# Where the high and low halves of the modulated activations are made, ScalarE or VectorE, in an eight-core hybrid block kernel

## The chip, the cores and the metric

The kernel runs on eight cores of one Trainium2 chip. Cores 0 to 3 are on one die, 4 to 7 on the other. Each core computes 128 of the 1024 tokens of the output and loads all weights itself; the cores exchange nothing. The metric is the device time in microseconds (us) of the slowest core, as the median of several executions.

## The reference

One layer of a streaming encoder (1024 tokens, width 1024, float32). What matters here is its beginning:

```python
mod = c_act @ ada_w[l] + ada_b[l]                      # 1 x 6144
sh1, sc1, g1, sh2, sc2, g2 = jnp.split(mod, 6, axis=-1)
h = rms_norm(x, norm1_w[l]) * (1.0 + sc1) + sh1        # adaLN modulation
z = h @ w_in[l]                                        # all projections
rq, rk, rv, rg, fq, fk, fv, ff, gr, gf = jnp.split(z, offs, axis=-1)
```

Retention (rq, rk, rv, rg), forgetting attention (fq, fk, fv, ff), the gates (gr, gf), the output projection, a SwiGLU feed-forward part and a last RMS norm follow.

## The kernel before

**Numbers as two halves.** A float32 product is made of three fp32r matmuls (`three`, lines 604 to 606): high times high, high times low, low times high. So each operand needs a high half (the value rounded to fp32r, mostly written by ScalarE) and a low half (the value minus its high half, written by VectorE in `lo`, line 1049). Weight pieces of 1024 columns land in `raw`; `hi_part` (ScalarE, line 901) and `lo_piece` (VectorE, line 1049) split them into `parts`, five slots long.

**The start.** `xnT` holds the normed activations transposed: eight slices k of 128 features, each 1152 columns wide (1024 tokens and the core's own 128 again). The modulation factors `amul` (scale) and `modT` (shift) come in four quarters q. For each quarter, VectorE (`mod_steps`, lines 1074 and 1077, five of the eight row blocks of `ada_w`) and GpSimd (lines 534 and 546, the other three row blocks, ten instructions of 128x256 for each quarter) multiply and sum, TensorE adds the sums over the partitions (`mod_sum`, lines 636 and 637) and VectorE finishes them (`mod_finish`, lines 1046 and 1089). A quarter serves two slices. Then for each slice k:

- ScalarE writes `xnT[k] * amul + modT` over `xnT[k]` (line 909) and copies that, rounded, into the high half `hT[:, 0, k]` (line 914). For k = 7 the first of the two is VectorE's (line 1125).
- VectorE subtracts: `hT[:, 1, k] = xnT[k] - hT[:, 0, k]` (`h_low`, through line 1049) and raises `h_lo`.
- TensorE's first job, `rk0` (`first_keys`), waits for `h_lo` slice by slice and does six matmuls with it. Ahead of its slices 1 and 3 it does the sums of quarters 2 and 3.

Each engine runs its own list in order. VectorE's is: steps of quarters 0 and 1, finish 0, piece 0, low half 0, finish 1; steps 2, low halves 1 and 2, finish 2; steps 3, low halves 3 and 4, finish 3; low half 5, line 1125 for slice 7, low halves 6 and 7; then pieces 1 to 5 and the take of `rk0`.

**What hangs on the last sum.** SyncE's queue holds back its load 4 and all later ones until `mod_summed` has reached 4, that is until the sum of quarter 3 is done, and so do GpSimd's loads of the other two thirds of `ada_w`, with its 32 multiplications (line 534, 128x1024) and 28 additions (line 563) behind them. TensorE then needs `rq` (pieces 1 to 4) and `rkB 1` (piece 5).

Of the kernel before, what the change touches and what calls it, by code (L numbers as in the profile page):

```python
# [16 lines left out]
ALU = mybir.AluOpType  # L17
ACT = mybir.ActivationFunctionType
# [5 lines left out]
KT = D // P  # L24
# [19 lines left out]
QUARTERS = 4  # L44
# [196 lines left out]
def hybrid_block(nc, x, x_own, c, ada_w, ada_b, ada_b_rows, norm1_w, w_in, b_f, ret_proj, fox_proj, w_out, norm2_w,  # L241
# [14 lines left out]
    with ctx:  # L256
        def sem(name):
            return ctx.enter_context(nc.semaphore(name))
# [3 lines left out]
        def at(kb, name, shape, dt=F32):  # L262

            with ExitStack() as st:
                if kb:
                    st.enter_context(nc.sbuf_tensor(f"pad{next(pads)}", [P, int(kb * 256)], F32))
                return st.enter_context(nc.sbuf_tensor("b_" + name, shape, dt))

        def f(ap):
            return ap.bitcast(F32)  # L270


        hT = at(0, "hT", [P, 2, KT, SX], F32R)
        xnT = at(36, "xnT", [P, KT, SX])
# [11 lines left out]
        modT, amul = small[:, 64:80], small[:, 80:88]  # L286
# [78 lines left out]
            sem(n) for n in ("cact_made", "eps_made", "ones_made", "sq_made", "root_made", "rstd_made", "xn_made"))  # L365
        xt_turned, xnT_made, acc1_step, acc1p_step, mod_summed, mod_made, amul_made = (
            sem(n) for n in ("xt_turned", "xnT_made", "acc1_step", "acc1p_step", "mod_summed", "mod_made", "amul_made"))
        h_mod, h_last, h_hi, h_lo = sem("h_mod"), sem("h_last"), sem("h_hi"), sem("h_lo")
        acc2_step, acc2_parts, acc2_low, s_mod4 = sem("acc2_step"), sem("acc2_parts"), sem("acc2_low"), sem("s_mod4")

        rq_made, rk_swapped, rk_part, rk_made = (
# [18 lines left out]
        START_UNITS = 2 * (TT + 1)  # L390
# [466 lines left out]
        def _(act):  # L857
# [46 lines left out]

            act.wait_ge(xnT_made, START_UNITS)
            for k in range(KT):
                if k < KT - 1:
                    act.wait_ge(amul_made, k // 2 + 1)
                    act.activation(xnT[:, k, :], xnT[:, k, :], ACT.Identity, scale=amul[:, k:k + 1],
                                   bias=modT[:, k:k + 1]).then_inc(h_mod, 1)  # L910
                    act.wait_ge(h_mod, k + 1)
                else:
                    act.wait_ge(h_last, 1)
                act.activation(hT[:, 0, k, :], xnT[:, k, :], ACT.Copy).then_inc(h_hi, 1)
            act.wait_ge(s_const, 64)

            def ring_ready(job, i=0):
# [3 lines left out]
            for step in steps[1:]:  # L921
# [9 lines left out]
                if step[0] == "forget":  # L931
# [7 lines left out]
                    act.activation(ff_l[:, :], ff_l[:, :], ACT.Ln, bias=1.0).then_inc(ff_ln, 1)  # L939
                    continue  # L940
                _, job, i = step
                kind, j = job
                cols = slice(j * HALF, (j + 1) * HALF)
# [100 lines left out]
        def _(dve):  # L1044
# [3 lines left out]
            def lo(o, value, hi):  # L1048
                return dve.tensor_tensor(o, value, f(hi), ALU.subtract)  # L1049
# [55 lines left out]
            dve.wait_ge(cact_made, 1)  # L1105
            def h_low(k):
                dve.wait_ge(h_hi, k + 1)
                lo(hT[:, 1, k, :], xnT[:, k, :], hT[:, 0, k, :]).then_inc(h_lo, 1)

            mod_steps(0)  # L1110
            mod_steps(1)
            mod_finish(0)
            lo_piece(0)
            h_low(0)
            mod_finish(1)
            for q in range(2, QUARTERS):
                mod_steps(q)
                h_low(2 * q - 3)
                h_low(2 * q - 2)
                mod_finish(q)  # L1120
            h_low(KT - 3)

            dve.wait_ge(xnT_made, START_UNITS)
            dve.wait_ge(amul_made, QUARTERS)
            dve.tensor_scalar(xnT[:, KT - 1, :], xnT[:, KT - 1, :], amul[:, KT - 1:KT], modT[:, KT - 1:KT], ALU.mult,
                              ALU.add).then_inc(h_last, 1)
            h_low(KT - 2)
            h_low(KT - 1)

# [4 lines left out]
            for step in steps[1:]:  # L1134
# [14 lines left out]
                if step[0] == "ada_parts":  # L1149

                    for q in range(4):
                        dve.wait_ge(acc2_parts, q + 1)
                        lo(acc2_lo[:, q * D:(q + 1) * D], acc2[:, q * D:(q + 1) * D],
                           acc2_hi[:, q * D:(q + 1) * D]).then_inc(acc2_low, 1)
                    continue
                _, job, i = step
                kind, j = job
                cols = slice(j * HALF, (j + 1) * HALF)
# [196 lines left out]
```

## Time and profile before

| | us |
|---|---|
| median of 3 runs | 703.77 (703.71 to 705.13) |
| span of the profiled execution, slowest core (7) | 703.2 |
| spans of the eight cores | 686.8 to 703.2 |
| TensorE busy | 590.7 (84%) |
| VectorE busy | 471.3 (67%) |
| ScalarE busy | 319.9 (45%) |
| GpSimd busy | 237.4 (34%) |

The span runs from the first to the last instruction of a core; the time of a run is that of the slowest core, 0.6 us above this span for the median. "Busy" is summed over the whole span, and the first 90 us, which the change touches, look different: there VectorE and GpSimd are busy nearly without a gap and TensorE is not.

### The profile page before, as it was taken

Reading aid. Unit: us, or ns where it says so; the run is one execution under the profiler, and the core shown is the slowest. Engines: PE = TensorE matmul, PEld = TensorE weight load, DVE = VectorE, ACT = ScalarE, POOL = GpSimd, SP = SyncE. Lnnn points to the kernel's source line nnn. Section 1 sums busy time; section 2 is a strip of 40 time slices with the busy share of each in tenths; the row PEclk is TensorE's granted clock in tenths of the full one; section 3 lists DMA queues with packets and bytes.
Section 4 is the critical chain, followed back from the end, with each engine's and each line's share of the span. In section 5 each row is a group of like instructions: output and inputs, shape, how many; then the busy total and the mean of one; then the engine's idle time right before and its main releaser. Section 6 shows DMA issues by size and latency. Waiting matters only on the chain.

```text
span 703.2 us, 7141 instructions; the slowest of 8 cores (686.8 to 703.2 us)
## 1 busy us (share of the span) xinstructions
PE 590.7 (84%) x2702; PEld 485.4 (69%) x2702; DVE 471.3 (67%) x456; ACT 319.9 (45%) x415; POOL 237.4 (34%) x157
## 2 busy tenths in 40 slices
PE   0756899658686858999999999999999787999976
PEld 0645776545665647888788888888888675877754
DVE  0579699999888878642666545413545769978874
ACT  3944531242223134642355543313445446867673
POOL 0398369999799993000101011000112300000000
PEclk9956899688698998999999999999999988999997
DMA  7995767535666654801346454502656999999990
GB/s 228 284 261 167 181 195 196 146 122 170 213 191 176 178 158 130 247 23 44 91 144 188 110 151 137 170 1 70 168 151 157 274 256 313 317 312 278 314 318 32
DMA packets 79824, 127.69 MB, mean 182 GB/s; under 512 B 6304, under 2 KB 37280, under 8 KB 79664
## 3 DMA queue, kind: packets, MB, share of 16 engines
q1 hardware_dynamic: 73488, 106.05, 51.0%
q0 software_dynamic: 5856, 21.04, 10.5%
q8 instruction: 21, 0.34, 0.2%
q10 hardware_dynamic: 448, 0.16, 0.1%
q14 instruction: 11, 0.09, 0.0%
HBM read 126.66 MB, written 0.57 MB: 181 GB/s over the span
## 4 chain that ended last, share of the span: by engine, by line
PE 48%; DVE 18%; DMA 14%; issue 10%; POOL 5%; ACT 5%; SPq 1%; DVEq 0%; ACTq 0%
PE ps L604 15%; PE ps L606 15%; PE ps L605 15%; DVE b_parts L1049 5%; DMA b_ada<-in_ada_w 4%; DVE b_rk_m L1046 3%; ACT b_parts L901 3%; DMA b_raw_tail<-in_w_gate 2%; POOL b_acc1p L546 2%; DVE b_rkT L1049 2%; DMA b_raw_tail<-in_w_down 2%; DMA b_raw_tail<-in_w_up 2%; DMA b_raw<-in_w_down 2%; DMA b_raw<-in_w_in 2%; POOL b_ada L534 2%
## 5 line engine op out<-in xcount | busy, mean ns | idle before, releaser
L1049 DVE TENSOR_TENSOR b_parts<-b_raw,b_parts 128x1024 fp32r<-128x1024 f32 (+1 forms) x102 | 154.8, 1546 | 28.1 <-ACT b_parts L901 27.6
L901 ACT ACTIVATE b_parts<-b_raw 128x1024 fp32r<-128x1024 f32 (+1 forms) x102 | 102.9, 1035 | 71.4 <-issue 37.9
L604 PE MATMUL ps<-b_hT,b_parts 128*128 128x512 f32 (+1 forms) x208 | 86.0, 413 | 3.8 <-DVE b_parts L1049 3.8
L563 POOL TENSOR_TENSOR b_acc<-b_acc,b_ada 128x1024 f32<-128x1024 f32 x28 | 85.2, 3041 | 2.2
L605 PE MATMUL ps<-b_hT,b_parts 128*128 128x512 f32 (+1 forms) x208 | 83.8, 403 | 0.0
L606 PE MATMUL ps<-b_hT,b_parts 128*128 128x512 f32 (+1 forms) x208 | 83.5, 401 | 0.0
L604 PE MATMUL ps<-b_parts,b_hT 128*128 128x512 f32 x200 | 80.0, 400 | 0.0
L605 PE MATMUL ps<-b_parts,b_hT 128*128 128x512 f32 x200 | 79.5, 398 | 0.0
L606 PE MATMUL ps<-b_parts,b_hT 128*128 128x512 f32 x200 | 79.3, 397 | 0.0
L581 POOL TENSOR_TENSOR b_raw<-b_raw,b_causal 128x1024 f32<-128x1024 f32 x8 | 19.2, 2399 | 172.8 <-DMA b_raw<-negf_rows 171.2
L1049 DVE TENSOR_TENSOR b_parts<-b_raw_tail,b_parts 128x1024 fp32r<-128x1024 f32 x53 | 63.6, 1222 | 13.2 <-ACT b_parts L901 12.3
L534 POOL TENSOR_TENSOR b_ada<-b_ada,b_small 128x1024 f32<-128x1024 f32 (+1 forms) x44 | 70.2, 1595 | 3.0 <-DMA b_ada<-in_ada_w 2.5
L901 ACT ACTIVATE b_parts<-b_raw_tail 128x1024 fp32r<-128x1024 f32 x53 | 55.1, 1058 | 19.8 <-DMA b_raw_tail<-in_w_down 7.5
L604 PEld LDWEIGHTS ps<-b_hT,b_parts 128*128 128x128 f32 (+1 forms) x208 | 39.4, 190 | 14.1 <-DVE b_parts L1049 4.4
L606 PEld LDWEIGHTS ps<-b_hT,b_parts 128*128 128x128 f32 (+1 forms) x208 | 39.2, 188 | 10.8
L605 PEld LDWEIGHTS ps<-b_hT,b_parts 128*128 128x128 f32 (+1 forms) x208 | 39.4, 190 | 9.8
L1049 DVE TENSOR_TENSOR b_v<-ps,b_v 128x512 fp32r<-128x512 f32 x16 | 11.0, 687 | 49.9 <-ACT b_v L998 49.9
L606 PEld LDWEIGHTS ps<-b_parts,b_hT 128*128 128x128 f32 x200 | 38.5, 193 | 8.3
L604 PEld LDWEIGHTS ps<-b_parts,b_hT 128*128 128x128 f32 x200 | 38.8, 194 | 8.0
L605 PEld LDWEIGHTS ps<-b_parts,b_hT 128*128 128x128 f32 x200 | 38.6, 193 | 8.0
L1049 DVE TENSOR_TENSOR b_kT<-ps,b_kT 128x512 fp32r<-128x512 f32 x16 | 11.0, 690 | 46.4 <-ACT b_kT L998 46.4
L604 PE MATMUL ps<-b_parts,b_h2T 128*128 128x512 f32 (+1 forms) x96 | 37.6, 392 | 1.2 <-DVE b_h2T L1049 0.6
(220 smaller groups left out, 1247.5 us busy)
## 6 DMA issues: line engine op xcount, KB each, us to landing
b_raw<-in_w_in SPq DMA_DIRECT2D x56, 512.0 KB, 5.2
b_ada<-in_ada_w POOLq DMA_DIRECT2D x32, 512.0 KB, 4.3
b_raw_tail<-in_w_up SPq DMA_DIRECT2D x17, 512.0 KB, 14.1
b_ada<-in_ada_w SPq DMA_DIRECT2D x8, 1024.0 KB, 15.7
b_raw_tail<-in_w_gate SPq DMA_DIRECT2D x15, 512.0 KB, 15.1
b_raw_tail<-in_w_down SPq DMA_DIRECT2D x14, 512.0 KB, 14.0
b_raw_early<-in_w_in SPq DMA_DIRECT2D x8, 512.0 KB, 5.9
b_raw<-negf_rows SPq DMA_DIRECT2D x8, 512.0 KB, 5.7
```

The lines of the kernel that those rows point to most:

```text
L534: return pool.tensor_tensor(o, a, cact[:, k:k + 1].to_broadcast([P, a.shape[1]]), ALU.mult)
L546: pool.tensor_tensor(o, o, a, ALU.add).then_inc(acc1p_step, 1)
L563: pool.tensor_tensor(dst, dst, ada2[:, i % 2, :], ALU.add).then_inc(acc2_step, 1)
L581: pool.tensor_tensor(raw_at(n), raw_at(n), causal[:, :], ALU.add).then_inc(masked, 1)
L604: pe.matmul(o, sh, mh, start=start, stop=False, **kw)
L605: pe.matmul(o, sh, ml, start=False, stop=False, **kw)
L606: return pe.matmul(o, sl, mh, start=False, stop=stop, **kw)
L901: act.activation(parts[:, m % SPLIT, 0, 0:size], raw_at(n)[:, 0:size], ACT.Copy).then_inc(hi_made, 1)
L1046: return dve.tensor_tensor(o, a, b, op)
L1049: return dve.tensor_tensor(o, value, f(hi), ALU.subtract)
```

## The change

ScalarE writes the high half `hT[:, 0, k]` directly from the modulation, in one instruction for each slice instead of two, and does so for all eight slices. VectorE, in `h_low(k)`, first makes the float32 value over `xnT[k]` with a tensor_scalar and then subtracts. The one such tensor_scalar that VectorE had before (line 1125) becomes the one of slice 7. The semaphore `h_last` goes; `h_mod` now orders VectorE's subtraction behind its own tensor_scalar. `h_hi` also keeps VectorE from writing over `xnT[k]` before ScalarE has read it.

```diff
@@ scalar engine
             for k in range(KT):
-                if k < KT - 1:
-                    act.wait_ge(amul_made, k // 2 + 1)
-                    act.activation(xnT[:, k, :], xnT[:, k, :], ACT.Identity, scale=amul[:, k:k + 1],
-                                   bias=modT[:, k:k + 1]).then_inc(h_mod, 1)
-                    act.wait_ge(h_mod, k + 1)
-                else:
-                    act.wait_ge(h_last, 1)
-                act.activation(hT[:, 0, k, :], xnT[:, k, :], ACT.Copy).then_inc(h_hi, 1)
+                act.wait_ge(amul_made, k // 2 + 1)
+                act.activation(hT[:, 0, k, :], xnT[:, k, :], ACT.Identity, scale=amul[:, k:k + 1],
+                               bias=modT[:, k:k + 1]).then_inc(h_hi, 1)
@@ vector engine
             def h_low(k):
                 dve.wait_ge(h_hi, k + 1)
+                dve.tensor_scalar(xnT[:, k, :], xnT[:, k, :], amul[:, k:k + 1], modT[:, k:k + 1], ALU.mult,
+                                  ALU.add).then_inc(h_mod, 1)
+                dve.wait_ge(h_mod, k + 1)
                 lo(hT[:, 1, k, :], xnT[:, k, :], hT[:, 0, k, :]).then_inc(h_lo, 1)
...
-            dve.wait_ge(xnT_made, START_UNITS)
-            dve.wait_ge(amul_made, QUARTERS)
-            dve.tensor_scalar(xnT[:, KT - 1, :], xnT[:, KT - 1, :], amul[:, KT - 1:KT], modT[:, KT - 1:KT], ALU.mult,
-                              ALU.add).then_inc(h_last, 1)
             h_low(KT - 2)
             h_low(KT - 1)
```

VectorE's list between the steps of quarter 2 and the end of the steps of quarter 3, before (`b_acc` is the sum of a quarter, `b_small` holds `modT` and `amul`):

```order
L1077 SCALAR_TENSOR_TENSOR b_acc<-b_ada,b_small,b_acc 128x512 [waits acc1_step] x4
L1049 TENSOR_TENSOR b_hT<-b_xnT,b_hT 128x1152 [waits h_hi] x2
L1046 TENSOR_TENSOR b_small<-ps,b_small 128x2x2 [waits mod_summed]
L1089 SCALAR_TENSOR_TENSOR b_small<-b_small 128x2 [waits mod_made]
L1074 TENSOR_SCALAR b_acc<-b_ada,b_small 128x512 [waits s_ada131,s_ada130]
```

and with the change:

```order
L1072 SCALAR_TENSOR_TENSOR b_acc<-b_ada,b_small,b_acc 128x512 [waits acc1_step] x4
L1103 TENSOR_SCALAR b_xnT<-b_xnT,b_small 128x1152 [waits h_hi]
L1044 TENSOR_TENSOR b_hT<-b_xnT,b_hT 128x1152 [waits h_mod]
L1103 TENSOR_SCALAR b_xnT<-b_xnT,b_small 128x1152 [waits h_hi]
L1044 TENSOR_TENSOR b_hT<-b_xnT,b_hT 128x1152 [waits h_mod]
L1041 TENSOR_TENSOR b_small<-ps,b_small 128x2x2 [waits mod_summed]
L1084 SCALAR_TENSOR_TENSOR b_small<-b_small 128x2 [waits mod_made]
L1069 TENSOR_SCALAR b_acc<-b_ada,b_small 128x512 [waits s_ada131,s_ada130]
```

Two tensor_scalars of 1152 columns now stand between the steps of quarter 2 and those of quarter 3. One more stands ahead of low half 0, and one ahead of every later low half.

ScalarE's list ends its part of the start like this before (slice 6, then slice 7, then pieces 1 and 2):

```order
L909 ACTIVATE b_xnT<-b_xnT,b_small 128x1152 [waits amul_made]
L914 ACTIVATE b_hT<-b_xnT 128x1152 [waits h_mod]
L914 ACTIVATE b_hT<-b_xnT 128x1152 [waits h_last]
L901 ACTIVATE b_parts<-b_raw 128x1024 [waits raw_in1,s_const]
L901 ACTIVATE b_parts<-b_raw 128x1024 [waits raw_in2]
```

and this is its whole part with the change (the last turned activations, piece 0, all eight slices, then the same pieces):

```order
L889 ACTIVATE b_xnT<-ps 128x4x128 [waits xt_turned] x14
L901 ACTIVATE b_parts<-b_raw 128x1024 [waits raw_in0]
L908 ACTIVATE b_hT<-b_xnT,b_small 128x1152 [waits amul_made,xnT_made]
L908 ACTIVATE b_hT<-b_xnT,b_small 128x1152 [waits amul_made] x7
L901 ACTIVATE b_parts<-b_raw 128x1024 [waits raw_in1,s_const]
L901 ACTIVATE b_parts<-b_raw 128x1024 [waits raw_in2]
```

Fifteen ScalarE instructions of 1152 columns have become eight, and ScalarE waits for nothing of VectorE's but `amul`. TensorE's, GpSimd's and SyncE's lists are the same as before.

## Rows read from the trace of the kernel before

**Rows 1.** Spans and mean granted TensorE clock of two cores.

```profile
core 1: 701.8 us, clock 0.915
...
core 7: 703.2 us, clock 0.915
```

**Rows 2.** Chain that ended last, core 7: start us, us, what.

```profile
71.81 0.37 SPq L507
...
72.22 12.41 DMA b_raw<-in_w_in
...
85.75 1.27 DVE b_parts L1049
```

**Rows 3.** Timeline, core 7, GpSimd: start, us, engine, line, operation [idle before].

```profile
26.98 1.05 POOL L534 TENSOR_TENSOR b_ada<-b_ada,b_small 128x256 f32<-128x256 f32 x1
...
45.67 0.61 POOL L534 TENSOR_TENSOR b_ada<-b_ada,b_small 128x256 f32<-128x256 f32 x1
46.36 0.72 POOL L546 TENSOR_TENSOR b_acc1p<-b_acc1p,b_ada 128x256 f32<-128x256 f32 x1
47.04 1.73 POOL L534 TENSOR_TENSOR b_acc1p<-b_ada,b_small 128x256 f32<-128x256 f32 x1
...
66.37 1.72 POOL L546 TENSOR_TENSOR b_acc1p<-b_acc1p,b_ada 128x256 f32<-128x256 f32 x1
...
82.52 1.89 POOL L534 TENSOR_TENSOR b_acc<-b_ada,b_small 128x1024 f32<-128x1024 f32 x1 [9.15 <-DMA b_ada<-in_ada_w]
```

**Rows 4.** Timeline, core 7, VectorE.

```profile
26.60 3.11 DVE L1059 TENSOR_SCALAR b_xt<-b_xt,b_small 128x1024 f32<-128x1024 f32 x3
...
46.66 1.63 DVE L1049 TENSOR_TENSOR b_hT<-b_xnT,b_hT 128x1152 fp32r<-128x1152 f32 x1 [1.54 <-ACT b_hT L914]
50.81 0.16 DVE L1046 TENSOR_TENSOR b_small<-ps,b_small 128x4 f32<-128x4 f32 x1 [2.52 <-PE ps L637]
...
56.61 3.45 DVE L1049 TENSOR_TENSOR b_hT<-b_xnT,b_hT 128x1152 fp32r<-128x1152 f32 x2
...
65.75 3.56 DVE L1049 TENSOR_TENSOR b_hT<-b_xnT,b_hT 128x1152 fp32r<-128x1152 f32 x2
71.82 0.16 DVE L1046 TENSOR_TENSOR b_small<-ps,b_small 128x4 f32<-128x4 f32 x1 [2.51 <-PE ps L637]
...
72.09 1.35 DVE L1049 TENSOR_TENSOR b_hT<-b_xnT,b_hT 128x1152 fp32r<-128x1152 f32 x1
73.36 0.87 DVE L1125 TENSOR_SCALAR b_xnT<-b_xnT,b_small 128x1152 f32<-128x1152 f32 x1
...
77.33 3.49 DVE L1049 TENSOR_TENSOR b_parts<-b_raw,b_parts 128x1024 fp32r<-128x1024 f32 x3
...
85.75 2.57 DVE L1049 TENSOR_TENSOR b_parts<-b_raw,b_parts 128x1024 fp32r<-128x1024 f32 x1 [3.79 <-ACT b_parts L901]
```

**Rows 5.** Timeline, core 7, ScalarE.

```profile
44.09 1.35 ACT L909 ACTIVATE b_xnT<-b_xnT,b_small 128x1152 f32<-128x1152 f32 x1 [2.47 <-DVE b_small L1089]
```

**Rows 6.** Timeline, core 7, TensorE.

```profile
68.24 0.56 PE L636 MATMUL ps<-b_small,b_acc 128*128 128x1 f32 x2 [3.49 <-POOL b_acc1p L546]
...
88.37 0.79 PE L604 MATMUL ps<-b_hT,b_parts 128*128 128x512 f32 x1 [2.85 <-DVE b_parts L1049]
```

**Rows 7.** Timeline, core 1, VectorE.

```profile
79.58 5.19 DVE L1049 TENSOR_TENSOR b_parts<-b_raw,b_parts 128x1024 fp32r<-128x1024 f32 x3
84.69 2.91 DVE L1049 TENSOR_TENSOR b_parts<-b_raw_early,b_parts 128x1024 fp32r<-128x1024 f32 x1
```

**Rows 8.** Timeline, core 1, GpSimd: last addition of quarter 1.

```profile
48.37 1.73 POOL L546 TENSOR_TENSOR b_acc1p<-b_acc1p,b_ada 128x256 f32<-128x256 f32 x1
```

**Rows 9.** Timeline, core 4, VectorE: finish of quarter 3.

```profile
71.10 0.16 DVE L1046 TENSOR_TENSOR b_small<-ps,b_small 128x4 f32<-128x4 f32 x1 [1.45 <-PE ps L637]
```

**Rows 10.** Line 1205 (take of the row sum), core 4: nanoseconds min/median/max, start us.

```profile
L1205 DVE COPY b_rsum<-ps x1: 676/676/676, 211.0 to 211.0; 128x512 f32<-128x512 f32 x1
```

**Rows 11.** The same line, core 7.

```profile
L1205 DVE COPY b_rsum<-ps x1: 678/678/678, 215.7 to 215.7; 128x512 f32<-128x512 f32 x1
```

More of the change, by code:

```diff
@@ L367, in hybrid_block @@
             sem(n) for n in ("xt_turned", "xnT_made", "acc1_step", "acc1p_step", "mod_summed", "mod_made", "amul_made"))
-        h_mod, h_last, h_hi, h_lo = sem("h_mod"), sem("h_last"), sem("h_hi"), sem("h_lo")
+        h_mod, h_hi, h_lo = sem("h_mod"), sem("h_hi"), sem("h_lo")
         acc2_step, acc2_parts, acc2_low, s_mod4 = sem("acc2_step"), sem("acc2_parts"), sem("acc2_low"), sem("s_mod4")
```

## The prediction

> **What bounds the kernel now.** I read the spans of the cores first. Core 7 ends last at 703.2 us, core 1 at 701.8 [rows 1]; nothing is exchanged, so the time is that of the worst of them, 0.6 above core 7's span for the median of 703.77. The change touches only about 44 to 80 us, so I went through that stretch with the chain of waits and the timelines of each engine.
>
> In the chain, core 7 is bound there by GpSimd's part of the modulation sums: its last addition begins at 66.37 and takes 1.72 [rows 3], so it ends at 68.1, and TensorE, which sat idle for 3.49, starts the sum of quarter 3 at 68.24 [rows 6]. That sum releases SyncE's load 4 at 71.81 and load 5 at 72.22; load 5 lands 12.41 later, and VectorE splits it at 85.75 [rows 2]. TensorE, done with `rq`, idles 2.85 and starts on it at 88.37 [rows 6]. So the start is a chain of GpSimd, one sum, one transfer and one split. ScalarE is not in it, apart from its copies of a piece. VectorE has two pockets of idle time: 2.51 ahead of its finish of quarter 3 at 71.82, and 3.79 ahead of piece 5 at 85.75 [rows 4].
>
> The second reading is how VectorE and GpSimd slow each other. A GpSimd instruction of 128x256 takes 0.61 alone (at 45.67, VectorE idle until 46.66) and 1.72 or 1.73 while VectorE does a low half (47.04, 66.37): a low half costs GpSimd 1.12. While VectorE ran three tensor_scalars of 1024 columns at 26.60, a GpSimd instruction took 1.05, so one of those costs GpSimd 0.44, and VectorE took 3.11/3 = 1.04 for each [rows 3, 4].
>
> **What goes.** ScalarE loses seven instructions of 1152 columns. Its writes of 1.35 [rows 5] remain. It waits 2.47 for `amul` at the first quarter already, and its writes stand ahead of VectorE's in every slice, so I cost this at zero. Even slice 7 needs no earlier high half: VectorE will be the late one.
>
> **What comes.** Seven tensor_scalars on VectorE. The same instruction stands at 73.36 and takes 0.87 with no GpSimd arithmetic beside it [rows 4]; with the dependent wait I take 0.90. Beside GpSimd, 1.04 for 1024 columns becomes about 1.15 for 1152; I take 1.0 for each of slices 1 and 2, between 0.90 and 1.15. Upon GpSimd I take 0.44 x 1152/1024 = 0.50 for each.
>
> *Slice 0.* ScalarE's write ends at 45.44 as before [rows 5]. Now the tensor_scalar starts there and the low half follows about 1 later, near the old 46.66. Before, the low half hit GpSimd's first instruction of quarter 2 (47.04), just behind the last of quarter 1 (46.36, 0.72) [rows 3]. Now the tensor_scalar falls on the instruction at 45.67 and pushes the last addition of quarter 1 by 0.5, into the low half, which costs it another 1.12 if VectorE is first. So the sum of quarter 1, and with it VectorE's finish at 50.81, for which VectorE idles 2.52 [rows 4], comes 0.5 to 1.6 later. I take 1.3, since the low half starts ahead of the pushed addition's turn.
>
> *Slices 1 and 2.* VectorE's steps of quarter 3 ended at 65.75 [rows 4]. Now: 65.75 + 1.3 + 2 x 1.0 = 69.05. The ends are 65.75 + 0.5 + 1.8 = 68.05 and 65.75 + 1.6 + 2.3 = 69.65. Below, up to 0.6 may be saved because GpSimd is then ahead and its last instructions no longer slow the last two steps; no row shows such a step alone, but a low half takes 3.45/2 = 1.73 beside GpSimd and 1.27 (72.09 to 73.36) alone, and 0.27 of two steps of 1.07 is 0.6.
>
> *GpSimd.* It ended at 68.1. Three tensor_scalars (slices 0 to 2) add 1.5; low half 3, which hit its last addition at 66.37, now comes after 69, so 1.12 goes: 68.5. Here the row says that a 1024-column tensor_scalar costs GpSimd 0.44 [rows 3]. [...]
>
> So **GpSimd hands the bound to VectorE**: the sum of quarter 3 starts at 69.05 + 0.14 = 69.2 instead of 68.24, 1.0 later, with ends of 0.3 (68.5) and 1.6.
>
> *What hangs on that sum.* Load 4, load 5 and GpSimd's two loads start 1.0 later. Nothing else moved in the queues. Piece 5 is ready for VectorE at 85.75 + 1.0 = 86.75, and TensorE starts on it at 89.4 instead of 88.37.
>
> *Is VectorE on time for it?* From 69.05, slices 3 and 4 take 2 x (0.90 + 1.27) = 4.3, so the finish of quarter 3 is at 73.4, not at 72.8 when the sum is ready: 1.6 later than 71.82. Slices 5 to 7 took 72.09 to 77.33, 5.24; now 3 x 2.17 = 6.5, that is 1.3 more. The last low half ends at 77.33 + 1.6 + 1.3 = 80.2 instead of 77.33. Pieces 1 to 4 ended at 85.75 - 3.79 = 81.96 and now end at 84.9: 1.9 ahead of 86.75. TensorE came to the end of `rq` at 88.37 - 2.85 = 85.52; moved by all of the 2.9 it is 88.4, still ahead of 89.4. So 2.9 of lateness on VectorE is covered by the wait for load 5, with 1.9 to spare. That cover is thin: GpSimd's first large multiplication (82.52, 1.89, now 83.5) [rows 3] meets piece 4, and one such meeting costs VectorE 1.7 (three pieces 5.19 in core 1 against 3.49 in core 7 [rows 4, 7]).
>
> **Sum.** Core 7: 703.2 + 1.0 = 704.2; the median 703.77 + 1.0 = 704.8. In core 1 VectorE has no such cover: after piece 4 it goes on at once [rows 7]. But there the low half of slice 0 already hits the last addition of quarter 1 (48.37, 1.73) [rows 8], so its finish of quarter 1 moves by 0.5 and not 1.3, and 2.9 - 0.8 = 2.1 reaches its chain: 701.8 + 2.1 = 703.9, still below core 7; with the full 2.9 it would be 704.7, inside the range below. Own range of this case: 704.1 to 705.7, from the ends 0.3 and 1.6 and 0.3 of scatter.
>
> **Rivals.** What a measurement can tell from no change here is about 0.2%, 1.4 us: 702.4 to 705.2.
>
> *B, the cover is gone.* Core 7 meets GpSimd's large multiplications twice before piece 5, as core 1 does in its four pieces: VectorE free at 84.9 + 3.4 = 88.3, against 85.75 before, 2.5 late. Time 703.77 + 2.5 = 706.3. It decides from 1.9 of delay between 80 and 87 us. For it: four of the eight cores have such long pieces. Against it: core 7's first multiplication came after piece 4, and it moves with the loads, by 1.0, against VectorE's 2.9.
>
> *C, later meetings fall better.* From the finish of quarter 3 to the take of the row sum core 7 takes 215.7 - 71.8 = 143.9, core 4 takes 211.0 - 71.1 = 139.9 [rows 4, 9 to 11], with the same instructions. The pattern in which VectorE and GpSimd meet there is worth 4.0, and the change shifts them against each other. If core 7 falls in the short pattern it ends at 704.2 - 4.0 = 700.2; but core 1, now at 701.8, then sets the time unless it does so too. So the time is about 701 if all late cores gain (703.77 + 1.0 - 4.0 = 700.8), and core 1's 703.9 + 0.6 = 704.5 if only core 7 does. Faster needs all of them.
>
> *D, nothing moves the sum.* If a tensor_scalar costs GpSimd nothing and the last steps of quarter 3 gain the full 0.6 and more, the sum stays where it is and the lateness of VectorE is covered: 703.8. It also stands for the case that the freed ScalarE time is simply idle time.
>
> *E, later meetings fall worse.* A new pattern longer than core 7's by 2 to 4: 706.8 to 708.8. No core shows one.
>
> **How the numbers follow.** A 0.45, of which 0.30 below 705.2 and 0.15 above; B 0.22; C 0.12; D 0.12; E 0.09, of which 0.03 is small enough to be inside the band. Faster: 0.12 (C). Same: 0.30 + 0.12 + 0.03 = 0.45. Slower: 0.15 + 0.22 + 0.06 = 0.43. The likeliest case gives 704.8. The range takes in A, B and D and a part of C: 701.8 to 707.2, leaving out half of C and most of E, and some of B.
>
> **What would show each step.** In core 7 of the changed kernel: eight ScalarE writes of 1.35 and no copies; seven more tensor_scalars of 0.9 to 1.15; the finish of quarter 1 near 52.1; the wait of the sum of quarter 3 put down to VectorE's steps and no longer to GpSimd, with its start near 69.2; VectorE without idle time ahead of the finish of quarter 3, near 73.4; load 5 issued near 73.2; the last low half ending near 80.2; idle time of VectorE ahead of piece 5 cut from 3.79 to about 1.9 or, in B, to none. The take of the row sum near 216.7 says A, near 218.2 B, near 212.7 C. I would be wrong altogether if the last sum began earlier than at 68.24, or if another core with a new pattern ended last.

## The result and the profile after

The changed kernel is slower. The comparison of its 20 runs with 20 runs of the kernel before gives a ratio of 1.0048, with a 95% interval of 1.0025 to 1.0072. On the 703.77 us of before that is 703.77 x 1.0048 = 707.1 us, 3.4 more (1.8 to 5.1). The plain medians are 708.3 and 703.65; both kernels have executions in which the cores of one die lose some per cent, the ratio leaves those out, and so it is the ratio that is used throughout.

Two rows of the changed kernel's page: its span and its busy times.

```profile
span 704.5 us, 7140 instructions; the slowest of 8 cores (692.0 to 704.5 us)
...
PE 601.7 (85%) x2702; PEld 494.9 (70%) x2702; DVE 474.3 (67%) x463; ACT 311.9 (44%) x408; POOL 235.4 (33%) x157
```

The profiled execution took 706.55 us. This page is that of core 1, and the page of before was that of core 7, so its busy times are compared in the mean of the eight cores: ScalarE lost 7.7 us of work (319.9 to 312.2) and VectorE gained 8.0 (467.7 to 475.7). Seven instructions of 0.87 are 6.1 of that; the rest is instructions that take longer beside GpSimd. Sums of busy time do not show where the kernel lost. Spans and clocks, against [rows 1]:

```profile
core 1: 704.5 us, clock 0.883
...
core 7: 692.0 us, clock 0.888
```

Core 7, which ended last before, is now the first to end; core 1 is last. So one core of one execution is a poor measure. What follows compares all eight cores, each counted from the start of its own finish of quarter 0, the first event that the change leaves alone. "Take" is the start of VectorE's first take of `rk0` (line 1046 before, 1041 after), with which the start ends. Each column is one execution.

| us after finish 0, mean of eight cores | before | after | changed kernel again |
|---|---|---|---|
| finish of quarter 1 | 8.5 | 8.8 | 8.7 |
| finish of quarter 2 | 17.8 | 20.0 | 20.2 |
| steps of quarter 3 end | 23.1 | 25.5 | 25.7 |
| finish of quarter 3 | 28.8 | 29.9 | 30.1 |
| from there to the end of the last low half | 5.6 | 7.6 | 7.1 |
| take | 44.2 (42.7 to 45.9) | 46.5 (42.9 to 50.0) | 46.6 (45.3 to 48.1) |
| scan of the forget gate (line 1147) | 264.6 | 266.5 | 266.3 |

The take comes 2.3 us later. Only 0.2 of that is lost by finish 1 (8.55 and 8.77 before rounding), and 1.9 is still there at 265. Finish 3 comes 1.1 later and the last low half another 2.0; against that, VectorE idles 1.4 less ahead of piece 5 (1.7 before, 0.3 after, in the mean of the cores), and its pieces take 0.6 longer. In the single cores the take moved by 0.2 (core 0) to 5.0 (core 3).

**Where VectorE's cover went.** VectorE of the changed kernel, core 7, from the timeline (start us, us, engine, line, operation, idle before), against [rows 4]:

```profile
43.46 0.88 DVE L1103 TENSOR_SCALAR b_xnT<-b_xnT,b_small 128x1152 f32<-128x1152 f32 x1 [0.35 <-ACT b_hT L908]
44.37 1.65 DVE L1044 TENSOR_TENSOR b_hT<-b_xnT,b_hT 128x1152 fp32r<-128x1152 f32 x1
50.33 0.16 DVE L1041 TENSOR_TENSOR b_small<-ps,b_small 128x4 f32<-128x4 f32 x1 [4.30 <-PE ps L637]
...
55.71 1.17 DVE L1103 TENSOR_SCALAR b_xnT<-b_xnT,b_small 128x1152 f32<-128x1152 f32 x1
...
62.92 4.05 DVE L1072 SCALAR_TENSOR_TENSOR b_acc<-b_ada,b_small,b_acc 128x512 f32<-128x512 f32 x4
66.89 0.87 DVE L1103 TENSOR_SCALAR b_xnT<-b_xnT,b_small 128x1152 f32<-128x1152 f32 x1
...
71.26 0.15 DVE L1041 TENSOR_TENSOR b_small<-ps,b_small 128x4 f32<-128x4 f32 x1
...
76.81 1.36 DVE L1044 TENSOR_TENSOR b_hT<-b_xnT,b_hT 128x1152 fp32r<-128x1152 f32 x1
78.09 3.49 DVE L1044 TENSOR_TENSOR b_parts<-b_raw,b_parts 128x1024 fp32r<-128x1024 f32 x3
81.49 2.92 DVE L1044 TENSOR_TENSOR b_parts<-b_raw_early,b_parts 128x1024 fp32r<-128x1024 f32 x1
84.33 2.91 DVE L1044 TENSOR_TENSOR b_parts<-b_raw,b_parts 128x1024 fp32r<-128x1024 f32 x1
87.16 0.68 DVE L1041 TENSOR_TENSOR b_rk_m<-ps,b_rope 128x512 f32<-128x512 f32 x1
```

Two pockets are gone: the one ahead of the finish of quarter 3, and the one of 3.79 ahead of piece 5. Pieces 4 and 5, the two before the take, last 2.92 and 2.91, because each lies across one of GpSimd's multiplications; before, piece 4 took 1.22, without such a meeting, and piece 5 already 2.57. GpSimd in the same core, against [rows 3]:

```profile
43.66 1.15 POOL L534 TENSOR_TENSOR b_ada<-b_ada,b_small 128x256 f32<-128x256 f32 x1
44.88 1.72 POOL L546 TENSOR_TENSOR b_acc1p<-b_acc1p,b_ada 128x256 f32<-128x256 f32 x1
...
64.59 1.05 POOL L546 TENSOR_TENSOR b_acc1p<-b_acc1p,b_ada 128x256 f32<-128x256 f32 x1
70.95 1.57 POOL L551 DMA_DIRECT2D b_ada<-in_ada_w  x2 [5.31 <-PE ps L637]
81.16 2.17 POOL L534 TENSOR_TENSOR b_acc<-b_ada,b_small 128x1024 f32<-128x1024 f32 x1 [8.64 <-DMA b_ada<-in_ada_w]
...
84.23 1.92 POOL L534 TENSOR_TENSOR b_acc<-b_ada,b_small 128x1024 f32<-128x1024 f32 x1
```

GpSimd's last addition now ends at 65.6, ahead of VectorE's steps (66.97); before it was the last of the two. TensorE, core 7, says the same, against [rows 6]: its sum of quarter 3 waits for VectorE.

```profile
67.08 0.56 PE L636 MATMUL ps<-b_small,b_acc 128*128 128x1 f32 x2 [3.46 <-DVE b_acc L1072]
...
87.30 0.55 PE L604 MATMUL ps<-b_hT,b_parts 128*128 128x512 f32 x1 [0.79 <-DVE b_parts L1044]
```

ScalarE, core 7, against [rows 5]: the writes of slices 0 and 1 in a row, each about 1.3 as before. It still waits ahead of them for `amul` (1.75 here, 2.47 before), and for nothing else.

```profile
42.08 2.59 ACT L908 ACTIVATE b_hT<-b_xnT,b_small 128x1152 fp32r<-128x1152 f32 x2 [1.75 <-DVE b_small L1084]
```

Part of the chain that ended last, core 1 (start us, us, what). From the finish of quarter 1 to the take it is one row of VectorE instructions, the new tensor_scalars (line 1103) among them; the one larger gap, 1.54 at 84.51, lies in VectorE's timeline inside the third of these pieces, across a multiplication of GpSimd (83.11 to 85.03):

```profile
56.94 1.10 DVE b_xnT L1103
...
67.38 0.75 DVE b_acc L1072
68.13 0.80 DVE b_xnT L1103
...
77.96 1.36 DVE b_hT L1044
79.32 5.19 DVE b_parts L1044 x3
```

How much cover each core had can be read from the idle time ahead of piece 5. Before, four cores had some: 2.22, 3.82, 3.63 and 3.79 in cores 2, 3, 5 and 7. After, one of eight has:

```profile
85.37 1.23 DVE L1044 TENSOR_TENSOR b_parts<-b_raw,b_parts 128x1024 fp32r<-128x1024 f32 x1 [2.07 <-ACT b_parts L901]
```

That is core 6. The worst take is core 3's, 50.0 after finish 0. There GpSimd's multiplication came early enough to meet slice 7's pair of instructions:

```profile
75.58 2.45 DVE L1103 TENSOR_SCALAR b_xnT<-b_xnT,b_small 128x1152 f32<-128x1152 f32 x1
78.07 3.39 DVE L1044 TENSOR_TENSOR b_hT<-b_xnT,b_hT 128x1152 fp32r<-128x1152 f32 x1
81.38 5.18 DVE L1044 TENSOR_TENSOR b_parts<-b_raw,b_parts 128x1024 fp32r<-128x1024 f32 x3
```

Slice 7's pair took 5.84 there instead of 0.87 + 1.36.

### The profile page after: what moved, and what is told of

Read it like the earlier page. It is cut to its first block, busy times and chain, and to the rows that moved or that the text cites. A ratio compares the mean times of both kernels' runs of the same rounds, so it can differ in the third digit from the quotient of the medians.

```text
span 704.5 us, 7140 instructions; the slowest of 8 cores (692.0 to 704.5 us)
## 1 busy us (share of the span) xinstructions
PE 601.7 (85%) x2702; PEld 494.9 (70%) x2702; DVE 474.3 (67%) x463; ACT 311.9 (44%) x408; POOL 235.4 (33%) x157
## 3 DMA queue, kind: packets, MB, share of 16 engines
q0 software_dynamic: 5856, 21.04, 10.7%
## 4 chain that ended last, share of the span: by engine, by line
PE 49%; DVE 23%; DMA 11%; issue 9%; ACT 4%; POOL 2%; SPq 1%; DVEq 0%; ACTq 0%
PE ps L604 16%; PE ps L606 15%; PE ps L605 15%; DVE b_parts L1044 7%; DMA b_ada<-in_ada_w 4%; DVE b_rk_m L1041 3%; ACT b_parts L901 2%; DMA b_raw_tail<-in_w_down 2%; DMA b_raw_tail<-in_w_gate 2%; DMA b_raw<-in_w_down 2%; DVE b_rk_sw L1041 2%; DVE b_rkT L1044 2%; DVE b_hT L1044 1%; DVE b_raw L1041 1%; PE ps L699 1%
## 5 line engine op out<-in xcount | busy, mean ns | idle before, releaser
L1044 DVE TENSOR_TENSOR b_parts<-b_raw,b_parts 128x1024 fp32r<-128x1024 f32 (+1 forms) x102 | 158.3, 1580 | 30.1 <-ACT b_parts L901 29.7
L604 PE MATMUL ps<-b_hT,b_parts 128*128 128x512 f32 (+1 forms) x208 | 88.2, 424 | 1.2 <-DVE b_parts L1044 1.2
L605 PE MATMUL ps<-b_hT,b_parts 128*128 128x512 f32 (+1 forms) x208 | 86.6, 416 | 0.0
L606 PE MATMUL ps<-b_hT,b_parts 128*128 128x512 f32 (+1 forms) x208 | 86.2, 414 | 0.0
L563 POOL TENSOR_TENSOR b_acc<-b_acc,b_ada 128x1024 f32<-128x1024 f32 x28 | 82.8, 2956 | 2.2
L901 ACT ACTIVATE b_parts<-b_raw_tail 128x1024 fp32r<-128x1024 f32 x53 | 54.9, 1056 | 15.5 <-DMA b_raw_tail<-in_w_down 7.2
L604 PEld LDWEIGHTS ps<-b_hT,b_parts 128*128 128x128 f32 (+1 forms) x208 | 40.8, 196 | 11.7 <-issue 2.3
L606 PEld LDWEIGHTS ps<-b_hT,b_parts 128*128 128x128 f32 (+1 forms) x208 | 40.8, 196 | 11.2 <-issue 2.7
L605 PEld LDWEIGHTS ps<-b_hT,b_parts 128*128 128x128 f32 (+1 forms) x208 | 40.9, 197 | 10.4 <-issue 2.6
L1044 DVE TENSOR_TENSOR b_kT<-ps,b_kT 128x512 fp32r<-128x512 f32 x16 | 11.1, 691 | 45.4 <-ACT b_kT L993 45.4
```

Source lines behind the costliest of these rows:

```text
L563: pool.tensor_tensor(dst, dst, ada2[:, i % 2, :], ALU.add).then_inc(acc2_step, 1)
L604: pe.matmul(o, sh, mh, start=start, stop=False, **kw)
L605: pe.matmul(o, sh, ml, start=False, stop=False, **kw)
L606: return pe.matmul(o, sl, mh, start=False, stop=stop, **kw)
L901: act.activation(parts[:, m % SPLIT, 0, 0:size], raw_at(n)[:, 0:size], ACT.Copy).then_inc(hi_made, 1)
```

## The experiments

My theory after the result: seven tensor_scalars on VectorE and what they do to GpSimd delay the take, the cover in front of piece 5 is too thin, and the delay goes to the end. The rivals: the loss comes with ScalarE's direct high half and its new timing; or it is noise; or it is what VectorE and GpSimd take from each other and not VectorE's own time. In the numbers below "take" is always the mean of eight cores after finish 0 (before 44.2), in one execution. Of the two kernels that have two such executions, one gave 46.5 and 46.6, the other 43.9 and 43.0, so a difference below 1 us decides little.

### The changed kernel once more

No edit.

> The changed kernel once more, on the chip of the next three. Theory V (VectorE's longer list: seven tensor_scalars of 0.9 to 1.2 us, of which some 2.4 us reach the take of rk0 and the end): ratio to before 1.003 to 1.005, and the take of rk0 46 to 47 us behind the finish of quarter 0, against 44.2 in the mean of the cores before. Theory P (only a luckier or unluckier pattern of meetings between VectorE and GpSimd later on): anywhere between 0.995 and 1.01, with the take of rk0 where it was.

Measured: ratio 1.0059 (1.0022 to 1.0096), take 46.6. The loss is there again, and so is its place; the last column of the table above is this run. The takes of the single cores are different (core 3 has no 50.0 now), the mean is not. The clock is not the cause: in the runs that are compared here, the granted clock was 0.893 in the mean for the changed kernel and 0.883 for the kernel before.

### ScalarE writes both values itself

```diff
@@ scalar engine, on the changed kernel
+                if k < KT - 1:
+                    act.activation(hT[:, 0, k, :], xnT[:, k, :], ACT.Identity, scale=amul.., bias=modT..).then_inc(h_mod, 1)
+                    act.wait_ge(h_mod, k + 1)
+                    act.activation(xnT[:, k, :], xnT[:, k, :], ACT.Identity, scale=amul.., bias=modT..).then_inc(h_hi, 1)
@@ vector engine, h_low
+                if k == KT - 1:
                     dve.tensor_scalar(xnT[:, k, :], xnT[:, k, :], amul.., modT.., ALU.mult, ALU.add).then_inc(h_mod, 1)
```

> One part alone: ScalarE writes the high half directly from the modulation, and then the float32 value in place, itself, in a second instruction (slices 0 to 6); VectorE only subtracts, as before. So the high half is made in the new way and VectorE's list is the old one. Theory V: no loss, ratio 1.000 (0.998 to 1.002), take of rk0 at 44.2 us behind the finish of quarter 0, VectorE idle 2.5 us ahead of the finishes of quarters 1 and 3 again. Rival S (the loss comes with the direct high half on ScalarE, for instance slower writes): ratio 1.003 to 1.005.

Measured: ratio 1.0002 (0.9977 to 1.0026), take 44.4, steps of quarter 3 at 23.1 and finish 3 at 28.4, all within 0.4 of the kernel before. VectorE in this kernel, core 1:

```profile
44.48 1.36 DVE L1051 TENSOR_TENSOR b_hT<-b_xnT,b_hT 128x1152 fp32r<-128x1152 f32 x1 [1.72 <-ACT b_xnT L912]
50.15 0.16 DVE L1048 TENSOR_TENSOR b_small<-ps,b_small 128x4 f32<-128x4 f32 x1 [4.31 <-PE ps L637]
...
73.39 1.36 DVE L1051 TENSOR_TENSOR b_hT<-b_xnT,b_hT 128x1152 fp32r<-128x1152 f32 x1 [1.53 <-ACT b_xnT L912]
```

So making the high half directly costs nothing by itself, and the loss needs the work on VectorE. One thing is not tested here: VectorE may begin only after ScalarE's second write (its first low half starts at 44.48), so the earlier start that the change gives it is absent too. ScalarE does slightly more than before (321.4 against 319.9 us busy in the mean of the cores), and the last low half comes 6.7 after finish 3 instead of 5.6, since it waits for ScalarE (the 1.53 above). The idle time ahead of piece 5 covers that: the take hardly moves. ScalarE's time was not what bound the start.

### The extra work on VectorE alone

Seven tensor_scalars that write `xnT[k]` over itself are put into the kernel before, ahead of low halves 0 to 6; ScalarE keeps its two steps.

```diff
@@ vector engine, h_low, on the kernel before
                 dve.wait_ge(h_hi, k + 1)
+                if k in (0, 1, 2, 3, 4, 5, 6):
+                    dve.tensor_scalar(xnT[:, k, :], xnT[:, k, :], 1.0, 0.0, ALU.mult, ALU.add).then_inc(h_twin, 1)
+                    dve.wait_ge(h_twin, k + 1)
```

> The other part alone: the kernel before, with ScalarE's two instructions for each slice, and on VectorE an additional tensor_scalar of 1152 columns in place (times 1.0, plus 0.0) ahead of each low half of slices 0 to 6. Theory V: the whole loss, ratio 1.003 to 1.005, take of rk0 2.0 to 2.7 us later than before (46.2 to 46.9 behind the finish of quarter 0). Rival S: ratio 1.000. If ScalarE's relief was worth something after all, this kernel is slower than the changed one by it.

Measured: ratio 1.0018 (0.9989 to 1.0047), take 45.1. That is a miss: I had expected the whole loss, a take of 46.2 to 46.9, and got 0.9 of 2.3. The difference to the changed kernel is already there at finish 1, which comes at 7.4 instead of 8.8. VectorE, core 1:

```profile
44.86 0.92 DVE L1109 TENSOR_SCALAR b_xnT<-b_xnT 128x1152 f32<-128x1152 f32 x1 [1.54 <-ACT b_hT L914]
45.82 1.76 DVE L1049 TENSOR_TENSOR b_hT<-b_xnT,b_hT 128x1152 fp32r<-128x1152 f32 x1
50.09 0.16 DVE L1046 TENSOR_TENSOR b_small<-ps,b_small 128x4 f32<-128x4 f32 x1 [2.51 <-PE ps L637]
```

GpSimd in the same core; the last addition of quarter 1 is the one at 45.24:

```profile
45.24 1.12 POOL L546 TENSOR_TENSOR b_acc1p<-b_acc1p,b_ada 128x256 f32<-128x256 f32 x1
46.33 1.73 POOL L534 TENSOR_TENSOR b_acc1p<-b_ada,b_small 128x256 f32<-128x256 f32 x1
```

With ScalarE's two steps the pair for slice 0 starts 1.2 later against GpSimd. Its low half then falls on quarter 2's first instruction, which nobody waits for; in the changed kernel it fell on quarter 1's last addition (1.72 at 44.88 above). So a new theory: **the early high half and the moved work collide** on quarter 1's last addition.

The kernel before is no clean zero for this theory. There too the low half of slice 0 falls on that addition in cores 1, 2, 4 and 6 ([rows 8] shows core 1), and finish 1 comes at 8.5 in the mean. The extra tensor_scalar pushes the low half off it and so gains 1.1 at finish 1. The 0.9 at the take is what is left of the loss behind that gain, not the price of the extra work by itself.

### The same time on VectorE, read from PSUM

```diff
@@ vector engine, h_low, on the kernel before, in place of the tensor_scalar of the last experiment
+                    dve.tensor_scalar(xt[:, 0, 0:720], pair[:, 0:720], 1.0, 0.0, ALU.mult, ALU.add).then_inc(h_twin, 1)
```

The source lies in PSUM. 720 columns take 0.90; the 1152 from SBUF, the twin of the last experiment, take 0.75 alone and 1.16 beside GpSimd.

> As the one with the extra tensor_scalars, but each reads 720 columns of PSUM and writes them into dead SBUF space, so that VectorE spends about the same time (a take of 512 columns of PSUM took 0.68 us, so about 0.9) and does not need the SBUF ports that GpSimd uses. Theory V: ratio 1.003 to 1.005, as with the tensor_scalars in SBUF, and the finish of quarter 3 as late. Rival L (it is the locking out of GpSimd that costs): ratio below 1.002, GpSimd's instructions beside the twins stay at 0.61 us, the finish of quarter 1 stays near 8.5 us behind that of quarter 0 and the finish of quarter 3 moves by less than 0.5 us.

Measured: ratio 1.0001 (0.9964 to 1.0038), take 45.3, finish 3 at 28.4 (the twin from SBUF: 45.1 and 29.3). VectorE, core 0:

```profile
55.27 0.90 DVE L1109 TENSOR_SCALAR b_xt<-ps 128x720 f32<-128x720 f32 x1
```

and GpSimd beside it, with 0.61 where the twin from SBUF makes it 1.12:

```profile
55.78 0.61 POOL L534 TENSOR_TENSOR b_ada<-b_ada,b_small 128x256 f32<-128x256 f32 x1
```

So what the two engines take from each other costs 0.9 at finish 3. At the take nothing of it shows, but the take can't settle the share: behind finish 3 this twin is the longer one, the last low half comes 0.3 later, and in cores 3 and 4 it then meets a multiplication of GpSimd. The ratios of the two twins can't be told apart.

### Only the early ones, only the late ones

The edit of the extra work, with `k in (0, 1, 2)` and with `k in (5, 6)`.

> The kernel before with the additional tensor_scalar (times 1.0, plus 0.0, in place) ahead of the low halves of slices 0 to 2 only, those ahead of the last sum. Theory V: they move the end of the steps of quarter 3 by about 1.6 us (as the seven did: 24.7 behind the finish of quarter 0 against 23.1), the finish of quarter 3 by 0.5 or less, because GpSimd bound it before, and the time behind that finish not at all (5.6). Take of rk0 44.2 to 44.8; ratio 1.000 to 1.001.

> The kernel before with the additional tensor_scalar ahead of the low halves of slices 5 and 6 only, behind the last sum. Theory V: finish of quarter 3 where it was (28.4 to 28.8), from there to the end of the last low half 6.5 us instead of 5.6, and the take of rk0 0 to 0.9 later (44.2 to 45.1), the more of it the fewer cores still wait for load 5. Ratio 1.000 to 1.001. If this kernel and the one with the early three are both near 1.000, neither half of the moved work alone makes the loss.

Measured: early, ratio 1.0001 (0.9976 to 1.0026), finish 3 at 29.6 (0.9 late), take 44.6; late, ratio 0.998 (0.9956 to 1.0004), take 44.3. Early ones delay the sum, but then VectorE has its cover left for the rest (four cores idle 2.06 to 3.61 ahead of piece 5); late ones eat into the cover without emptying it (five cores idle 1.61 to 3.13). With all seven, two cores have some left. The takes fit the reading that the cover is one stock that every part of the change draws from, 0.4 and 0.1 late for the parts and 0.9 for all seven; but slices 3 and 4 were not run alone, and differences of this size are within what two executions of one kernel show.

### Slice 0 kept away from the last additions of quarter 1

VectorE waits, ahead of `h_low(0)`, until GpSimd has done its part of quarter 1.

```diff
@@ vector engine, on the changed kernel, and on the kernel before
+            dve.wait_ge(acc1p_step, 4 * ADA1P_STEPS)
             h_low(0)
```

> The changed kernel, but VectorE does not begin slice 0 until GpSimd has ended its share of quarter 1 (one more wait on the semaphore acc1p_step). Theory H (the early high half lets VectorE's pair of slice 0 fall on GpSimd's last two instructions of quarter 1, whose sum all later steps wait for: 1.15 and 1.72 us each instead of 0.61 and 0.72): finish of quarter 1 at 7.4 behind that of quarter 0 instead of 8.7, end of the steps of quarter 3 at 24.5 instead of 25.6, take of rk0 at 45.3 to 45.6 instead of 46.6, ratio 1.002 to 1.003. Theory V alone, without H: nothing changes, take at 46.6, ratio 1.005.

> The kernel before with that same wait. Theory H: finish of quarter 1 at 7.4 instead of 8.5 in the mean of the cores, but the last sum is bound by GpSimd, whose work is not less, so the finish of quarter 3 stays within 0.5 of 28.8 and the ratio is 0.998 to 1.001. It shows whether the wait is worth something by itself.

Measured, changed kernel: finish 1 at 7.0 instead of 8.8, take 45.2 instead of 46.5, ratio 1.0015 (0.9983 to 1.0048). VectorE, core 4: it waits 2.69 for GpSimd, and then its pair leaves only 0.86 of idle time ahead of finish 1, where core 7 of the changed kernel showed 4.30.

```profile
45.56 1.15 DVE L1103 TENSOR_SCALAR b_xnT<-b_xnT,b_small 128x1152 f32<-128x1152 f32 x1 [2.69 <-POOL b_acc1p L546]
46.74 1.65 DVE L1044 TENSOR_TENSOR b_hT<-b_xnT,b_hT 128x1152 fp32r<-128x1152 f32 x1
49.25 0.16 DVE L1041 TENSOR_TENSOR b_small<-ps,b_small 128x4 f32<-128x4 f32 x1 [0.86 <-PE ps L637]
```

GpSimd, core 4: quarter 1's last addition (44.80) takes 0.72, and the pair falls on two instructions of quarter 2.

```profile
44.80 0.72 POOL L546 TENSOR_TENSOR b_acc1p<-b_acc1p,b_ada 128x256 f32<-128x256 f32 x1
...
46.05 1.13 POOL L534 TENSOR_TENSOR b_ada<-b_ada,b_small 128x256 f32<-128x256 f32 x1
47.26 1.72 POOL L546 TENSOR_TENSOR b_acc1p<-b_acc1p,b_ada 128x256 f32<-128x256 f32 x1
```

In the trace this bears the collision out: without it the changed kernel's take comes 46.5 - 45.2 = 1.3 earlier. In the ratio, 1.0015 against 1.0048, the intervals overlap, so the time points the same way without proving it.

On the kernel before the same line gave 0.9987 (0.9959 to 1.0016), with a take of 43.9. Since the ratio lay below 1, it was run again:

> The kernel before with the wait for GpSimd's quarter 1 ahead of slice 0, timed a second time, because its first interval (0.9959 to 1.0016) leaves both a gain and nothing open. Theory H with the cover of GpSimd's bound: take of rk0 within 0.5 of 44.2 in the mean of the cores, ratio 0.998 to 1.001. If the wait is worth something by itself: ratio below 0.998 again.

Measured: 1.0005 (0.9973 to 1.0036), take 42.9. There is no gain in the time that can be measured. In the trace there is one, 0.3 and 1.2 at the take, with finish 1 at 7.7 and 7.4 instead of 8.5. So the wait helps both kernels, and the 1.3 above is not a share of what the change added: with slice 0 held in both, the takes are 45.2 and 43.9 or 43.0, and the work that moved to VectorE still costs 1.3 to 2.3. Only 0.1 to 1.0 of the 2.3 can then be put down to slice 0.

### Twice the extra work

To see how much a delay of the take is worth at the end, a second tensor_scalar is put ahead of low halves 0 to 6 of the changed kernel.

```diff
@@ vector engine, h_low, on the changed kernel
                 dve.wait_ge(h_mod, k + 1)
+                if k < KT - 1:
+                    dve.tensor_scalar(xnT[:, k, :], xnT[:, k, :], 1.0, 0.0, ALU.mult, ALU.add).then_inc(h_twin, 1)
+                    dve.wait_ge(h_twin, k + 1)
```

> The changed kernel with the dose doubled: another tensor_scalar (times 1.0, plus 0.0, in place) ahead of each low half of slices 0 to 6. Theory V: now every core is bound by VectorE from the first slice to the take of rk0. Three more before the end of the steps of quarter 3 (about 3 x 1.0), two more up to the finish, two more behind it: the take goes from 46.6 to 51 to 53 behind the finish of quarter 0, and the ratio from 1.005 to 1.010 to 1.014. If only the pattern of later meetings counted, it would be anywhere between 0.998 and 1.01.

Measured: take 54.9, ratio 1.0158 (1.0052 to 1.0264), scan at 275.8. The take is 10.7 later than before, the scan 11.2, and 1.58% of 703.77 is 11.1 us (3.7 to 18.6). The central values agree with a delay that, with the cover gone, reaches the end about one for one. The interval, from few runs, would also allow a third of that. The second seven instructions cost 8.4 at the take, more than the 51 to 53 that I had expected of it. They take 7 x 0.79 = 5.5 themselves. The rest is meetings: finish 3 to the end of the last low half should take 6.9 + 2 x 0.79 = 8.5 and took up to 13.7, and pieces met GpSimd too. VectorE, core 0:

```profile
71.29 0.76 DVE L1107 TENSOR_SCALAR b_xnT<-b_xnT 128x1152 f32<-128x1152 f32 x1
...
84.76 6.88 DVE L1044 TENSOR_TENSOR b_parts<-b_raw,b_parts 128x1024 fp32r<-128x1024 f32 x3
```

Three pieces took 6.88 instead of 3.49.

### An attempt to win it back by order

The wait ahead of slice 0 stays, and the low halves 1 and 5 move forward, to where I expected VectorE to wait for the sums.

```diff
@@ vector engine, on the changed kernel, and on the kernel before
+            dve.wait_ge(acc1p_step, 4 * ADA1P_STEPS)
             h_low(0)
+            h_low(1)
             mod_finish(1)
-            for q in range(2, QUARTERS):
-                mod_steps(q)
-                h_low(2 * q - 3)
-                h_low(2 * q - 2)
-                mod_finish(q)
-            h_low(KT - 3)
+            mod_steps(2)
+            h_low(2)
+            mod_finish(2)
+            mod_steps(3)
+            h_low(3)
+            h_low(4)
+            h_low(5)
+            mod_finish(3)
```

> The changed kernel with the wait of the hold kernel, and low half 1 moved ahead of the finish of quarter 1, where VectorE idles, and low half 5 ahead of the finish of quarter 3. Theory V: one pair of 2.2 to 2.9 us less stands before the last sum, which GpSimd binds again (finish of quarter 3 at 28.5 to 29), and two pairs instead of three behind the finish (4.4 instead of 6.9). Take of rk0 at 43 to 44.5, ratio 0.998 to 1.001.

> The kernel before with the same wait and the same two low halves moved. The last low half ends 1.3 earlier (4.3 behind the finish of quarter 3 instead of 5.6), which helps only cores that do not wait for load 5: take of rk0 at 43 to 43.8 instead of 44.2, ratio 0.996 to 1.000. A candidate to beat both kernels.

Measured, changed kernel: take 49.5, not the 43 to 44.5 that I had expected; ratio 1.0051 (1.0024 to 1.0079). VectorE, core 0:

```profile
73.58 0.15 DVE L1041 TENSOR_TENSOR b_small<-ps,b_small 128x4 f32<-128x4 f32 x1
...
75.35 0.88 DVE L1103 TENSOR_SCALAR b_xnT<-b_xnT,b_small 128x1152 f32<-128x1152 f32 x1 [1.42 <-ACT b_hT L908]
...
77.54 2.45 DVE L1103 TENSOR_SCALAR b_xnT<-b_xnT,b_small 128x1152 f32<-128x1152 f32 x1
```

TensorE, core 0, the last matmuls of the sum of quarter 3:

```profile
68.77 0.49 PE L637 MATMUL ps<-b_small,b_acc1p 128*128 128x1 f32 x2
```

GpSimd, core 0:

```profile
76.37 3.00 POOL L534 TENSOR_TENSOR b_acc<-b_ada,b_small 128x1024 f32<-128x1024 f32 x1 [5.53 <-DMA b_ada<-in_ada_w]
```

Low half 5 ahead of the finish put the finish of quarter 3 at 31.3 instead of 29.9, VectorE then had to wait 1.42 for ScalarE, which can write slices 6 and 7 only after that finish, and GpSimd, whose loads hang on the sum and not on the finish, had its large multiplication ready just when slice 7's pair ran. The wait that I wanted to fill was not there. In this core the sum was ready at 69.3 and the finish came at 73.58, behind three pairs of instructions; two pairs had been enough to fill the time of the sum, as VectorE's missing idle time ahead of finish 3 in the changed kernel shows. Low half 1 did harm as well: ahead of finish 1 it put that finish at 9.1, where the wait alone had brought it to 7.0. The take is 5.3 later than before, the scan 4.4 (269.0), and the time 3.6 (1.7 to 5.6), so here less than the whole delay may have reached the end.

On the kernel before, the ratio was 1.0041 (0.9929 to 1.0153), which decides nothing. The take was 43.0, at the early end of the 43 to 43.8 that I had expected, but not for the reason given: the last low half still came 5.6 after finish 3, not 4.3, because there ScalarE's two steps for slice 6 set it, and it is finish 3 that came earlier (28.0 instead of 28.8).

None of the versions is measurably faster than the kernel before.

## Where the prediction was wrong and where it was right

Forecast were 704.8 and, as the likeliest outcome by a little (0.45 against 0.43 for slower), no measurable change; measured were 707.1 and a loss. The range of 701.8 to 707.2 just holds the value, at its very edge.

**The step that failed** is "Is VectorE on time for it?", with its result that "2.9 of lateness on VectorE is covered by the wait for load 5, with 1.9 to spare", and with it the choice of core 7 as the core that sets the time. In seven of eight cores there is no idle time left ahead of piece 5. Even in core 7 it is gone, where pieces 4 and 5 both met a multiplication of GpSimd (2.92 and 2.91). The take came 2.3 later in the mean, not 1.0. In core 7 itself it came 0.9 later, close to the 1.0 of the sum, but by another way: the forecast delay was that of load 5, with VectorE waiting for it, and VectorE did not wait. That agreement is luck. Rival B had this mechanism, with 2.5 at the take and 706.3, and stands nearest to the result; I gave it 0.22. Its 2.5 was worked out for core 7, though, with two meetings ahead of piece 5, where one came; it fits the mean of the eight. What I weighed wrongly against it was one core's timeline: in core 7 the first multiplication had come after piece 4, but the moment at which GpSimd's load lands varies from core to core and from run to run (idle of 4.71, 6.58 and 8.64 ahead of it in cores 3, 1 and 7), and with eight cores, the slowest of which counts, one core's timeline could not carry the sum. The rows for it were there: four cores had long pieces already, and in core 1 VectorE had no cover.

**Slice 0: right for core 7.** The pair starts as soon as ScalarE's write ends, and its low half, 1.65, falls on the last addition of quarter 1 (1.72). Finish 1 was forecast 8.7 after finish 0 in core 7 and came 8.9 after it. For core 1 a delay of 0.5 was forecast and none came (9.1 before, 8.9 after): four cores had the collision already, and in the mean finish 1 moved by 0.2. The wait ahead of slice 0 shows that the collision is worth 1.3 at the take of the changed kernel, but up to 1.2 in the kernel before too.

**Slices 1 and 2, and the bound handed over: right.** Tensor_scalars beside GpSimd took 1.17 in core 7, a little over my 1.15; steps of quarter 3 ended 25.5 after finish 0, forecast 25.6; the sum waits for VectorE; finish 3 came 29.9 after finish 0, forecast 30.0; the last low half ended 36.8 after it, forecast 36.8. A single step without GpSimd beside it took 0.75 (the chain of core 1, 67.38), against 0.98 to 1.12 beside it, so the gain that I had bounded at 0.6 for two steps is real, about 0.3 for the one step that got it.

**GpSimd's price: right in size.** A 128x256 instruction beside a tensor_scalar took 1.12 to 1.15 instead of 0.61, so 0.51 to 0.54, forecast 0.50. Two terms beside it were off. An addition goes from 0.72 to 1.72 beside a low half, so 1.0 and not the 1.12 that was taken off for low half 3. And GpSimd's last addition, forecast to end 25.1 after finish 0 in core 7 (68.5), ended 24.2 after it (65.6); as VectorE bound the sum, the time did not feel it. The Trainium skill, "SBUF — State Buffer", section "Who interferes with whom", says that VectorE, in a mode that uses two ports, and GpSimd contend for a shared pair of ports: whoever issues first has it for the whole instruction, and the other blocks. Where a long GpSimd instruction lies across a short one of VectorE, the rows bear that out (2.45 for 0.88 in core 3); where tensor_scalars and low halves alternate with short instructions of GpSimd, VectorE loses 0.3 to 0.4 on each, and a tensor_scalar costs GpSimd 0.5, not its whole 0.87.

**ScalarE at zero: right**, as far as the runs show: with ScalarE's work put back and a little added, the take moved by 0.2 and the ratio by nothing.

**C, later meetings.** Core 7 took the row sum 171.3 after finish 0 instead of 172.3, and its scan came at 264.7 instead of 267.2, so it did fall into a shorter pattern and even ended first. The mean of the eight moved the other way, to 175.7 from 171.1 at the row sum, and was back at +1.9 at the scan. A pattern of one core said nothing of the slowest of eight. **D** is out: the sum moved. **E**: core 3, with 188.2 at the row sum and 271.2 at the scan, is such a case, but its delay begins at the take already, and the second run of the kernel has no take beyond 48.1. The rival named new patterns after the take, and no run shows that they cost the time anything.

**From the start to the end.** The delay at the take is 2.3 to 2.4, the time's 3.4 has an interval from 1.8. The doubled kernel agrees with delays that pass on about one for one, within a wide interval; the kernel with the new order lost 5.3 at the take and 3.6 in time. Whether the missing 1.0 is the interval or the worst of eight cores losing more than the mean stays open.

## What to carry to other kernels

Moving work from an engine with idle time to a busier one costs nothing only as far as the busier one idles ahead of the waits that release others. List those pockets of idle time in every core, not only in the slowest one, and let all parts of a change draw from the same stock. Where two engines slow each other, ask for each moved instruction which instruction of the other engine it will now meet and who waits for that one: here one line that holds VectorE back took 1.3 us from the take. Then put the same line into the kernel before: it gained there too, 0.3 and 1.2 in two executions, so not all of the 1.3 was the change's. And before filling a wait, look whether the changed kernel still has it: a pair of instructions put ahead of a finish that had no idle time left delayed everything behind it.

## What was unexpected in the hardware

- A tensor_scalar of 128x1152 float32 took 0.88 with two operands of one value for each partition and 0.76 with two constants, both in place and both with no GpSimd arithmetic beside them (core 0 of the doubled kernel).
- A scalar_tensor_tensor of 128x512 took 0.75 with GpSimd done and 0.98 to 1.12 beside it.
- A tensor_scalar that reads PSUM left GpSimd at 0.61; the one that reads SBUF made it 1.12 to 1.15.
- A two-input instruction of VectorE across a 128x1024 multiplication of GpSimd took 1.7 (1024 columns) or 2.0 (1152 columns) longer; the multiplication itself went from 1.9 to between 2.0 and 3.0.
